# Sample-state updates of a gated linear attention layer: two visits of four products in place of four visits of two

## What was changed

All four sample states are updated in one visit, in step 5 for the first key half and in step 7 for the second. The four products use the array rows 0-31, 32-63, 64-95 and 96-127, and write banks 2 and 3, bank 4 and bank 5. The masked keys `klm` lie one sequence to each group of 32 rows, and GpSimd copies the values of tile 9 to three groups of rows in place of one.

```diff
-        klm = A.alloc([128, 2, 256], BF16)
+        klm = A.alloc([128, 256], BF16)
...
-                if 4 <= i < 8:
-                    pair, dc = divmod(i - 4, 2)
-                    if i == 4:
+                if i in (5, 7):
+                    dc = (i - 5) // 2
+                    if i == 5:
                         e.wait_ge(*at("kdn", h, 2))
+                        e.wait_ge(*at("klm", h))
                         e.wait_ge(*at("v", h, 9))
                         e.wait_ge(*at("v9", h))
-                    bs = [pick("tr", "sus", h, 2 * pair + r, dc) for r in range(2)]
-                    for r in range(2):
-                        rows = slice(32 * r, 32 * r + 32)
-                        e.matmul(psum[bs[r]][:, :], lhsT=klm[rows, pair, dc * 128:(dc + 1) * 128], rhs=v_s[rows, 9, :], start=True, stop=True).then_inc(*done("sus", h, 2 * pair + r, dc))
-                        freed[bs[r]] = ("Ss", h, 2 * pair + r, dc)
+                    bs = [pick("tr", "sus", h, 0, dc), pick("tr", "sus", h, 1, dc), take((4, 6)[(i + 1) % 2], "sus", h, 2, dc), take(5, "sus", h, 3, dc)]
+                    for j in range(4):
+                        rows = slice(32 * j, 32 * j + 32)
+                        e.matmul(psum[bs[j]][:, :], lhsT=klm[rows, dc * 128:(dc + 1) * 128], rhs=v_s[rows, 9, :], start=True, stop=True).then_inc(*done("sus", h, j, dc))
+                        freed[bs[j]] = ("Ss", h, j, dc)
...
                     for j in (2 * pair, 2 * pair + 1):
-                        r = 32 * (j % 2)
-                        ins = act(klm[r:r + 32, pair, :], psb[BANK["kn", h, 2]][0:32, 768:1024], AF.Copy, scale=segm[0:32, j:j + 1])
-                    ins.then_inc(*done("klm", h, pair))
+                        ins = act(klm[32 * j:32 * j + 32, :], psb[BANK["kn", h, 2]][0:32, 768:1024], AF.Copy, scale=segm[0:32, j:j + 1])
+                    ins.then_inc(*(done("klm", h) if pair else done("klm", h, 0)))
...
                     tt(v_s[:T, i, :], psum[BANK["o", h, i]][:T, :], srt[i % 2][:T, :], ALU.mult).then_inc(*done("p", h, i))
-                    if 4 <= i < 8:
-                        pair, dc = divmod(i - 4, 2)
-                        for j in (2 * pair, 2 * pair + 1):
+                    if i in (5, 7):
+                        dc = (i - 5) // 2
+                        for j in range(4):
                             e.wait_ge(*at("sus", h, j, dc))
                             e.wait_ge(*at("sSb", h, j))
                             stt(sSf[j][:, dc, :], sSf[j][:, dc, :], ebl[:, dc, 9 + j:10 + j], psum[BANK["sus", h, j, dc]][:, :], ALU.mult, ALU.add).then_inc(*done("Ss", h, j, dc))
...
-                e.tensor_copy(out=v_s[32:64, 9, :], in_=v_s[0:32, 9, :]).then_inc(*done("v9", h))
+                for j in range(1, 4):
+                    ins = e.tensor_copy(out=v_s[32 * j:32 * j + 32, 9, :], in_=v_s[0:32, 9, :])
+                ins.then_inc(*done("v9", h))
```

## The program it belongs to

```python
def step(S, inp):
    qc, kc, vc, gc = inp
    b = jnp.cumsum(gc, axis=2)
    o_inter = jnp.einsum('bhtd,bhde->bhte', qc * jnp.exp(b), S)
    ...
    b_last = b[:, :, -1:, :]
    S_new = (jnp.exp(b_last[:, :, 0, :])[..., None] * S
             + jnp.einsum('bhsd,bhse->bhde', kc * jnp.exp(b_last - b), vc))
    return S_new, o_inter + o_intra
```

## Where the time went without the edit

| | us |
|---|---|
| time, median of 3 runs | 1246.95 |
| the profiled execution, its own time | 1248.94 |
| span of its slowest core (core 2) | 1247.4 |
| spans of its eight cores | 1236.6 to 1247.4 |
| TensorE busy (products) | 1205.7 (97%) |
| VectorE busy | 582.0 (47%) |
| ScalarE busy | 562.6 (45%) |
| GpSimd busy | 96.7 (8%) |

### Its profile

One profiled execution on the slowest core, in us unless ns is written; L12 is line 12 of the kernel. 1 busy time (PEld: TensorE's weight loads), 2 busy tenths in 40 slices (PEclk: granted clock), 3 DMA queues, 4 the chain that ended last, 5 costly groups with the idle time before them and its releaser, 6 DMA issues.

```text
span 1247.4 us, 23572 instructions; the slowest of 8 cores (1236.6 to 1247.4 us)
## 1 busy us (share of the span) xinstructions
PE 1205.7 (97%) x8450; PEld 649.9 (52%) x8450; DVE 582.0 (47%) x992; ACT 562.6 (45%) x1148; POOL 96.7 (8%) x131
## 2 busy tenths in 40 slices
PE   2899999999999999999999999999999999999997
PEld 2465674554464455445544454556655555554443
DVE  3466451135424622561365555532256555667255
ACT  4575435156416631752363334421146464767223
POOL 0100110001000100010001111100000000000000
PEclk9899999999999999999999999999999999999999
DMA  8898692442744673485329998636534545457944
GB/s 205 211 168 181 134 142 73 68 68 98 124 69 68 145 128 56 95 177 78 69 68 219 203 188 188 136 57 126 78 58 68 94 69 96 69 122 170 168 160 177
DMA packets 110936, 151.89 MB, mean 122 GB/s; under 512 B 5352, under 2 KB 84776, under 8 KB 108600
## 3 DMA queue, kind: packets, MB, share of 16 engines
q0 software_dynamic: 83776, 87.60, 43.0%
q1 hardware_dynamic: 26488, 62.12, 16.5%
q10 hardware_dynamic: 560, 0.66, 0.1%
HBM read 193.58 MB, written 29.10 MB: 179 GB/s over the span
## 4 chain that ended last, share of the span: by engine, by line
PE 92%; DMA 5%; ACT 1%; issue 1%; DVE 1%; SPq 0%; POOL 0%; DVEq 0%; ACTq 0%; POOLq 0%
PE ps L352 30%; PE ps L750 17%; PE ps L527 10%; PE ps L681 9%; PE ps L422 3%; PE ps L446 3%; DMA sb_wbuf<-w_in_a 3%; DMA arena<-xw 2%; PE ps L353 2%; PE ps L365 2%; PE ps L790 2%; PE ps L458 2%; PE ps L763 1%; PE ps L544 1%; PE ps L550 1%; PE ps L359 1%
## 5 line engine op out<-in xcount | busy, mean ns | idle before, releaser
L1207 DVE TENSOR_TENSOR arena<-ps,arena 128x512 f32<-128x512 f32 (+8 forms) x344 | 194.4, 569 | 433.2 <-PE ps L528 151.1
L844 ACT ACTIVATE arena<-arena 128x512 bf16<-128x512 f32 (+8 forms) x363 | 265.0, 750 | 269.7 <-DVE arena L1207 202.7
L352 PE MATMUL ps<-sb_wbuf,arena 128*128 128x512 bf16 (+1 forms) x1590 | 360.8, 379 | 0.0
L844 ACT ACTIVATE arena<-ps 128x512 bf16<-128x512 f32 (+8 forms) x343 | 176.6, 552 | 323.1 <-PE ps L353 101.5
L352 PEld LDWEIGHTS ps<-sb_wbuf,arena 128*128 128x128 bf16 (+1 forms) x1590 | 151.8, 98 | 182.2 <-issue 7.4
L750 PE MATMUL ps<-arena,sb_wbuf 128*128 128x384 bf16 (+1 forms) x1440 | 230.0, 313 | 0.0
L750 PEld LDWEIGHTS ps<-arena,sb_wbuf 128*128 128x128 bf16 x1440 | 138.4, 98 | 82.9 <-issue 11.9
L527 PE MATMUL ps<-arena,sb_wbuf 128*128 128x384 bf16 (+1 forms) x720 | 128.1, 330 | 0.0
L681 PE MATMUL ps<-sb_wbuf,arena 128*128 128x512 bf16 x540 | 123.3, 379 | 0.2 <-DVE arena L1207 0.2
L1207 DVE TENSOR_TENSOR arena<-ps,sb_gvec 128x512 bf16<-128x512 bf16 (+4 forms) x142 | 104.7, 777 | 37.2 <-PE ps L366 24.3
L1207 DVE TENSOR_TENSOR arena<-arena 128x1024 bf16<-128x1024 bf16 (+4 forms) x121 | 74.1, 618 | 56.4 <-ACT arena L844 52.1
(11 more groups left out here) (123 smaller groups left out, 860.8 us busy)
## 6 DMA issues: line engine op xcount, KB each, us to landing
sb_wbuf<-w_in_a POOLq DMA_DIRECT2D x24, 1024.0 KB, 14.3
arena<-xw SPq DMA_DIRECT2D x16, 1024.0 KB, 10.4
sb_wbuf<-w_in_b POOLq DMA_DIRECT2D x16, 1024.0 KB, 13.3
sb_wbuf<-w_in_a POOLq DMA_DIRECT2D x20, 512.0 KB, 17.0
arena<-xw SPq DMA_DIRECT2D x36, 256.0 KB, 6.6
arena<-st_in SPq DMA_DIRECT2D x16, 512.0 KB, 12.5
ssamp<-arena SPq DMA_DIRECT2D x16, 512.0 KB, 3.6
sb_wbuf<-w_out_a POOLq DMA_DIRECT2D x8, 1024.0 KB, 16.0
```

What stands on the lines that cost most here:

```text
L352: e.matmul(psum[b][:T, 0:nco], lhsT=xTt[:, k, c0:c0 + T], rhs=wt[:, k, wc:wc + nco], start=k == 0, stop=False)
L844: return e.activation(out=out, in_=in_, func=func, **kw)
L1207: return e.tensor_tensor(out=out, in0=in0, in1=in1, op=op)
```

## Timing with the edit

The kernel now needs 0.83% more time.

| | before | after |
|---|---|---|
| time, median | 1247.20 us (4 runs: 1246.77, 1246.95, 1247.45, 1268.90) | 1257.80 us (4 runs, 1257.31 to 1258.03) |
| ratio after / before | | 1.0083, 95% interval 1.0069 to 1.0096 |
| the profiled execution, its own time | 1248.94 us | 1257.89 us |
| span of its slowest core | 1247.4 us (core 2) | 1256.4 us (core 4) |
| TensorE busy | 1205.7 us (97%) | 1202.7 us (96%) |

The kernel became 10.6 us slower (10.85 us without the run of 1268.90 us).

A forecast was written before the change was run, and what follows sets the result against it. TensorE was taken to bound the changed part. Bank waits add 8 x 1.9 = 15.2 us, saved visits remove 3.3 us, +12 us: 1247 + 12 = 1259 us, range 1252 to 1266 us.

The forecast's parts named there:

- TensorE bounds this part: In the gate steps TensorE, 97% busy over the span, goes from projection to state products and back with no gap.
- Four products cost what two cost: Four products in four row groups cost about the same as two; eight of sixteen visits fall away, 3.3 us saved.
- The fourth product waits close to 0.9 us for VectorE's second addition: At a visit, TensorE waits close to 0.9 us, hand-over included, until VectorE has added bank 5's state product.
- The next step's second state product comes 1.9 us later: After a visit, bank 5 opens at V+5.9, its next product wanted it at V+4.0; 8 x 1.9 = 15.2 us added.
- However the wait is split between the two places: Ahead of the visit or in the step behind: whatever the split, the second state product comes 1.9 us later.
- Nothing more is lost: VectorE's chain catches up within the step following a visit, so no further time is lost, nor any won back.
- Stores of the sample states lie off the path: Stores of the sample states, like the longer copies on GpSimd, lie off the path; no time was added for them.
- only the saved visits count, 1243.5 us: Strongest other side: VectorE's four updates do not hold bank 5 when TensorE returns; time 1243.5 us; no separate chance given.

## Afterwards

### Why the prediction was right, and which term of it was off

The prediction said 1259 us, 12 us more than before, within 1252 to 1266; measured were 1257.8 us, 10.6 us more.

The main cause: with four products in one visit, two more banks are needed, and one of them, bank 5, is first waited for and then held across the next step's start. TensorE stands twice for VectorE, 0.93 us ahead of a visit and 0.82 us behind it, 8 times. That adds 8 x 1.75 = 14.0 us; the eight visits that fall away save 8 x 0.41 = 3.3 us; the balance is 10.7 us. That the slowest core's time moved by this to 0.1 us is in part chance: the mean over the eight cores grew by 11.7 us.

- "TensorE bounds this part": held. VectorE was 47% busy before the change, and that did not help: its work came between two TensorE instructions that shared a bank.
- "Four products cost what two cost": held, 0.40 us against 0.39, and a visit with nothing to wait for takes the same 0.33 us to the next projection. The Trainium skill, "TensorE: Matmul & The Clock Gate", section "Measured speedup vs the span model", puts products in different row groups about 4 ns apart, by which four would last an estimated 0.379 + 3 x 0.004 = 0.391 us (0.379 us is one product in the trace); the trace agrees: 0.40 us, with starts 3 to 5 ns apart.
- "The fourth product waits close to 0.9 us for VectorE's second addition": held, 0.93 us on the path. All four products wait, since the program asks for all banks first; the next projection stands behind the fourth either way.
- "The next step's second state product comes 1.9 us later": the mechanism held, and this is the term that was mis-sized. It came 1.75 us later. The bank opened at V+5.75, not V+5.9 (V: where the visit would begin undisturbed). The four updates took 2.71 us, where the prediction had taken 2.85 us from a run of two updates and two state additions. The 0.15 us that it took from a hand-over from VectorE to ScalarE is what TensorE needs too. 8 x 0.15 = 1.2 us is nearly all of the gap between 12 and 10.6 us.
- "However the wait is split between the two places": held, and shown. With the fourth product in bank 7 the idle time ahead of the visit fell from 0.86 to 0.21 us and the one behind it rose from 0.65 to 1.52 us; the kernel took 1259.4 us.
- "Nothing more is lost": held within 1 us. The ten steps of a head grew by 2.7 us, which four times is 10.7 of the 11.7 us by which the mean core grew. Putting the four visits back and keeping layout and copies gave 1247.24 us against 1247.45 before, so these cost nothing.
- "Stores of the sample states lie off the path": this held for the change (it waits for weights for 0.4 to 0.7 us, on three cores of eight), but only because the next weight load followed the first store of the burst by 4.6 us or more. With VectorE's order turned to free the bank first, and the fourth product in bank 7, the ten steps were 0.21 us shorter than before, the load followed by 1.9 us (1.3 us less because the sequence that is stored first was now updated third, the rest less because TensorE no longer waited), and the kernel still took 1256.7 us: it waited 2.4 to 3.5 us for those weights and up to 6.8 us for tiles of x. With the visits one step earlier the same kernel took 1244.5 us on the slowest of cores 0 to 3, against 1246.7 before. The change itself, moved one step earlier, stayed 9.3 us slower, so late stores are not its cause.
- The other side, "only the saved visits count, 1243.5 us", did not come, and no run shows its gain of 3.3 us. The nearest, with another bank, another order of updates and earlier stores, has ten steps shorter by 0.2 us a head, 0.8 us in all; its visits still wait 0.2 us each.

The Trainium skill, "TensorEngine Tiling (Array Packing)", section "Gotcha 1: PSUM Pressure", says that row tiles write to different banks and so raise the demand for banks. The trace agrees: four products last as long as two, and the waits for a bank cost 1.75 us a visit.

### What to carry to other kernels

When products are packed side by side, cost the banks and not the products: for each bank that is added, write down when its last reader frees it and when its next writer wants it, on both sides. If a bank must be shared, let the reader serve first the bank that is wanted first. Work that is bunched also bunches its stores; see which load leaves just behind them, for waits that were taken away may have been what kept the two apart. A turned order of updates also moves the stores that wait for them; whether to turn the stores with it is the next thing to try here.

### What the runs showed of the hardware

- A wait of TensorE for weights can cost more than its length, and its length does not tell whether it does. In the run with the fourth product in bank 7 and VectorE's order turned, all eight cores waited at the same place. On four of them (2.43, 3.22, 3.29 and 3.44 us without work) the next 15 products of 384 columns took 3.91 to 4.96 us; on the other four (2.56, 2.61, 3.13 and 3.50 us) they took the usual 2.60 us. For core 3, with 3.29 us, the windows view follows; columns: stretch, its length, busy us of TensorE, its weight loads, VectorE, ScalarE and GpSimd with the number of instructions, granted clock, DMA share, GB/s. The clock is 1.00 in the wait, 0.60 in the stretch behind it (partly at the lower level of 1.2 GHz), then 1.00 again (2.4 GHz).

```profile
457.60:460.90 3.30, 0.04 (x4) 0.01 (x1) 0.00 (x0) 1.08 (x4) 2.62 (x4) 1.00 0.26 21
460.90:465.20 4.30, 4.28 (x16) 2.13 (x17) 0.00 (x0) 0.00 (x0) 0.94 (x2) 0.60 0.89 113
465.20:467.80 2.60, 2.60 (x18) 1.56 (x16) 0.56 (x1) 0.00 (x0) 0.00 (x0) 1.00 1.13 180
```

- From the end of VectorE's last update to the TensorE product that waited for its bank went 0.15 us, as much as to a waiting ScalarE.
- The sixteen shorter waits of the change, 0.65 to 0.87 us each, cost no clock: 0.995 on the slowest core, before and after.
- Four stores of 512 KB, issued together around the start of a weight load, took 5.7 us to land, where the last two of four spread ones took 3.2, and the weights took 28.7 us in place of 25.1. The further ahead of the load the burst went out, the sooner the weights landed after their issue: 28.6 to 30.7 us with 1.9 us between first store and load, 22.9 to 24.2 us with 9.2. The weights were late only in the third head, where the copies of the old key and value windows (2 x 480 KB) stand in the same stretch.
